# Block 1's gated feed-forward: the up projection's high-weight products taken 512 columns wide, one PSUM bank a tile

## The diff under test

Units up1 to up10 of layers 0 and 1 join the wide ones. Each tile of 128 channels gets a bank of its own: columns 0 to 255 gather `w_hi` times x_hi and `w_lo` times x_hi, columns 256 to 511 gather `w_hi` times x_lo. ACT copies the second half of each bank to E in SBUF (`cross_terms`), DVE adds it to the first half and then scales (`scale_tiles`), and taps, silu and product follow as before, now with silu and product in the bank of tile 0 instead of banks 4 to 7. On ACT, the copies for tiles 0 and 1 come ahead of the next unit's piece 0, those for tiles 2 and 3 behind silu; pieces 1 and 2 are rounded between the last tap of the gate half and silu, pieces 3 and 4 between the second copies and the last tap of the other half.

```diff
--- before.py
+++ after.py
@@ -412,6 +412,7 @@
         xn_ready = sem("xn_ready")
         xs_ready = sem("xs_ready")
         ff_scaled = sem("ff_scaled")
+        ff_cross = sem("ff_cross")
         vec_ready = sem("vec_ready")
         zero_ready = sem("zero_ready")
         max_ready = sem("max_ready")
@@ -549,7 +550,7 @@
         NARROW = {"2vv", "3vv"}
         BY_TOKENS |= NARROW
         SPLIT = BY_CHANNELS | BY_TOKENS | BY_ROWS
-        WIDE = {f"{L}up{j}" for L in (2, 3) for j in range(1, FF_UNITS)}
+        WIDE = {f"{L}up{j}" for L in range(4) for j in range(1, FF_UNITS)}
         AFTER_NORM = {"eq", "odq"} | {f"{L}up0" for L in range(4)} | {"2qr0", "3qr0"}
         FIRST_ROWS = {f"{L}down0" for L in range(4)} | {f"{L}oret0" for L in (2, 3)}
         LAST_ROWS = {f"{L}down{DOWN_UNITS - 1}" for L in range(4)}
@@ -639,6 +640,13 @@
             name = {"m": "norm_mix", "x": "norm_xattn", "f": "norm_ffn"}[key[1]] + ("_g_2" if L >= 2 else "")
             r0 = ROWS[name][0] + 8 * (L % 2)
             return lambda k: vecs[:, r0 + k:r0 + k + 1]
+
+        def up_tile(L, j, q, c):
+
+            name = f"{L}up{j}"
+            if name in WIDE:
+                return bank[B.uses[name, 2 * q + c][0]][:, 0:SEQ]
+            return bank[B.uses[name, q][0]][:, c * SEQ:(c + 1) * SEQ]
 
         def turned_bank(key, k):
 
@@ -1837,23 +1845,33 @@
                 first_unit(f"{L}up0", f"{L}f")
                 r0 = ROWS["ffn_conv"][0] + L * 3 * 2 * FF_TILES + 2 * 2 * FF_TILES
 
+                def cross_terms(j, q):
+
+                    if j == 0:
+                        return
+                    n = L * FF_UNITS + j
+                    if q == 0:
+                        act.wait_ge(ff_scaled, 2 * n)
+                    for c in (2 * q, 2 * q + 1):
+                        key = (f"{L}up{j}", c)
+                        B.wait_full(act, key)
+                        copy(E[:, c, 0:SEQ], bank[B.uses[key][0]][:, SEQ:2 * SEQ]).then_inc(ff_cross, 1)
+
                 def last_tap(j, q):
 
                     n = L * FF_UNITS + j
-                    key = (f"{L}up{j}", q)
-                    b = B.uses[key][0]
                     act.wait_ge(ff_scaled, 2 * n + q + 1)
                     if q == 0 and n >= 2:
                         act.wait_ge(ff_h, n - 1)
                     for c in range(2):
                         row = r0 + q * FF_TILES + 2 * j + c
-                        m = copy(f_y[j % 2][:, 2 * q + c, :], bank[b][:, c * SEQ:(c + 1) * SEQ], scale=vecs[:, row:row + 1])
+                        m = copy(f_y[j % 2][:, 2 * q + c, :], up_tile(L, j, q, c), scale=vecs[:, row:row + 1])
                     m.then_inc(ff_in, 1)
 
                 def silu(j):
 
                     act.wait_ge(ff_conv, L * FF_UNITS + j + 1)
-                    A(bank[4 + j % 2][:, :], f_y[j % 2][:, 0:2, :].rearrange("p a b -> p (a b)"), ACT.Silu).then_inc(ff_act, 1)
+                    A(bank[B.uses[f"{L}up{j}", 0][0]][:, :], f_y[j % 2][:, 0:2, :].rearrange("p a b -> p (a b)"), ACT.Silu).then_inc(ff_act, 1)
 
                 for j in range(FF_UNITS):
                     following = f"{L}up{j + 1}" if j + 1 < FF_UNITS else f"{L}down0"
@@ -1865,12 +1883,17 @@
                         silu(j)
                         round_weights(following, HELD + 1)
                     else:
+                        last = j + 1 == FF_UNITS
+                        cross_terms(j, 0)
+                        round_weights(following, 0, 1)
                         last_tap(j, 0)
-                        round_weights(following, 0, 2)
+                        round_weights(following, 1, HELD - 1)
                         silu(j)
-                        round_weights(following, 2, HELD - 1 if j + 1 == FF_UNITS else HELD)
+                        cross_terms(j, 1)
+                        if not last:
+                            round_weights(following, HELD - 1, HELD + 1)
                         last_tap(j, 1)
-                        round_weights(following, HELD - 1 if j + 1 == FF_UNITS else HELD)
+                        round_weights(following, HELD - 1 if last else HELD + 1)
                     if L == 1:
                         for part in ((0,), (), (1, 2), (3, 4), (5, 6), (7, 8), (9, 10), (11, 12))[j] if j < 8 else ():
                             load_block2(part)
@@ -2429,6 +2452,20 @@
                 v = bank[b][:, :].rearrange("p (a b) -> p a b", a=2)
                 tt(v, v, two(R_b[:, :]), ALU.mult).then_inc(ff_scaled, 1)
 
+            def scale_tiles(L, j, q):
+
+                if j == 0:
+                    return scale_bank((f"{L}up{j}", q))
+                for c in range(2):
+                    dve.wait_ge(ff_cross, 4 * (L * (FF_UNITS - 1) + j - 1) + 2 * q + c + 1)
+                    v = up_tile(L, j, q, c)
+                    tt(v, v, E[:, 2 * q + c, 0:SEQ], ALU.add)
+                drain()
+                for c in range(2):
+                    v = up_tile(L, j, q, c)
+                    m = tt(v, v, R_b[:, :], ALU.mult)
+                m.then_inc(ff_scaled, 1)
+
             def scale_wide(name, cs):
 
                 for c in cs:
@@ -2442,12 +2479,15 @@
                     m = tt(bank[b][:, 0:SEQ], bank[b][:, 0:SEQ], E[:, c, 0:SEQ], ALU.add)
                 m.then_inc(ff_scaled, 1)
 
-            def split_hidden(v, hi, lo, j):
-
+            def split_hidden(b, hi, lo, j):
+
+                v = bank[b][:, :].rearrange("p (a b) -> p a b", a=2)
                 drain()
                 nc.vector.tensor_copy(hi[:, 2 * j:2 * j + 2, :], v)
                 drain()
                 tt(lo[:, 2 * j:2 * j + 2, :], v, hi[:, 2 * j:2 * j + 2, :], ALU.subtract).then_inc(ff_h, 1)
+                drain()
+                nc.vector.tensor_copy(small[:, 22, 1:2], small[:, 23, 1:2]).then_inc(empty[b], 1)
 
             def ffn_conv(L):
                 norm(f"{L}f")
@@ -2456,7 +2496,7 @@
 
                 def earlier_taps(j, q):
 
-                    b, y = B.uses[(f"{L}up{j}", q)][0], f_y[j % 2]
+                    name, y = f"{L}up{j}", f_y[j % 2]
                     dve.wait_ge(ff_in, 2 * (L * FF_UNITS + j) + q + 1)
                     for tap in (1, 0):
                         late = 2 - tap
@@ -2464,25 +2504,28 @@
                             drain()
                         for c in range(2):
                             row = r0 + tap * 2 * FF_TILES + q * FF_TILES + 2 * j + c
-                            m = stt(y[:, 2 * q + c, late:], bank[b][:, c * SEQ:(c + 1) * SEQ - late], vecs[:, row:row + 1],
+                            m = stt(y[:, 2 * q + c, late:], up_tile(L, j, q, c)[:, 0:SEQ - late], vecs[:, row:row + 1],
                                     y[:, 2 * q + c, late:], ALU.mult, ALU.add)
-                    m.then_inc(empty[b], 1)
+                            if tap == 0 and j and (q or c):
+                                m.then_inc(empty[B.uses[name, 2 * q + c][0]], 1)
+                            if tap == 0 and j == 0 and q and c:
+                                m.then_inc(empty[B.uses[name, q][0]], 1)
                     drain()
                     if q == 0:
                         nc.vector.tensor_copy(small[:, 22, 0:1], small[:, 15, 0:1]).then_inc(ff_conv, 1)
 
                 for j in range(FF_UNITS):
-                    scale_bank((f"{L}up{j}", 0))
+                    scale_tiles(L, j, 0)
                     if j == 0:
-                        scale_bank((f"{L}up{j}", 1))
+                        scale_tiles(L, j, 1)
                     earlier_taps(j, 0)
                     if j:
-                        scale_bank((f"{L}up{j}", 1))
+                        scale_tiles(L, j, 1)
                     earlier_taps(j, 1)
                     dve.wait_ge(ff_act, L * FF_UNITS + j + 1)
-                    product = bank[6 + j % 2][:, :]
-                    tt(product, bank[4 + j % 2][:, :], f_y[j % 2][:, 2:4, :].rearrange("p a b -> p (a b)"), ALU.mult)
-                    split_hidden(product.rearrange("p (a b) -> p a b", a=2), f_hi, f_lo, j)
+                    b = B.uses[f"{L}up{j}", 0][0]
+                    tt(bank[b][:, :], bank[b][:, :], f_y[j % 2][:, 2:4, :].rearrange("p a b -> p (a b)"), ALU.mult)
+                    split_hidden(b, f_hi, f_lo, j)
 
             cross(0)
             ffn_conv(0)
```

## The program it belongs to

```python
D_MODEL, SEQ = 1024, 256
D_FF = 256 * ((8 * D_MODEL // 3 + 255) // 256)      # 2816

def causal_dwconv(x, w):
    K = w.shape[0]
    S = x.shape[1]
    xp = jnp.pad(x, ((0, 0), (K - 1, 0), (0, 0)))
    y = xp[:, 0:S] * w[0]
    for j in range(1, K):
        y = y + xp[:, j:j + S] * w[j]
    return y

def conv_ffn(xn, w_up, conv_w, w_down):
    h = causal_dwconv(xn @ w_up, conv_w)            # (256, 1024) @ (1024, 5632), FFN_CONV = 3 taps
    g, u = jnp.split(h, 2, axis=-1)
    return (jax.nn.silu(g) * u) @ w_down
...
    for layer in range(DEPTH):                      # DEPTH = 2
        ...
        h = h + conv_ffn(rmsnorm(h, norm_ffn[layer]), ffn_w_up[layer], ffn_conv[layer], ffn_w_down[layer])
```

## Baseline

| | before |
|---|---|
| time, median of 3 runs | 2053.02 us (2051.0 to 2055.3) |
| profiled execution, time / span | 2050.96 / 2048.9 us |
| PE busy | 2005.5 us (98%), 12383 matmuls |
| PE weight loads busy | 1747.4 us (85%) |
| POOL busy | 1623.5 us (79%) |
| ACT busy | 1088.3 us (53%) |
| DVE busy | 862.1 us (42%) |
| granted clock of TensorE | 0.993 |
| chain that ended last | PE 83%, POOL 6%, DVE 3%, ACT 3% |
| up units of layer 0, 215 to 340 us: PE / DVE / ACT / POOL busy | 125.00 / 78.44 / 79.90 / 111.35 of 125 us |
| up units of layer 2, 1290 to 1400 us: PE / DVE / ACT / POOL busy | 110.00 / 64.67 / 55.91 / 100.51 of 110 us |

### One profiled run, no edit

The page is one execution under the profiler, slowest core; times in us unless marked ns, Lnnn a source line. Parts: engine busy times, 40 slices in busy tenths (PEclk is TensorE's granted clock), DMA queues, the critical chain, the costliest instruction groups (busy, mean ns, idle before and its releaser), DMA issues.

```text
span 2048.9 us, 32354 instructions
## 1 busy us (share of the span) xinstructions
PE 2005.5 (98%) x12383; PEld 1747.4 (85%) x12383; DVE 862.1 (42%) x2020; ACT 1088.3 (53%) x2124; POOL 1623.5 (79%) x1292
## 2 busy tenths in 40 slices
PE   9999999999999999999999989999999999999998
PEld 8798999898888999898778858888987788678886
DVE  4512565066522466082313273553432412644541
ACT  4454666466354566444454585554444544865543
POOL 6595898977495898998899518999997897268997
PEclk9999999999999999999999999999999999999999
DMA  9753555553053675565456605655554467135553
GB/s 306 143 186 123 181 187 176 185 172 103 28 179 123 208 236 185 185 199 171 144 185 193 205 2 165 204 187 185 185 185 145 156 195 230 63 120 174 191 201 108
DMA packets 244272, 343.14 MB, mean 167 GB/s; under 512 B 8820, under 2 KB 172756, under 8 KB 243990
## 3 DMA queue, kind: packets, MB, share of 16 engines
q1 hardware_dynamic: 231832, 330.83, 49.3%
q10 hardware_dynamic: 12285, 10.24, 2.5%
HBM read 336.85 MB, written 4.19 MB: 166 GB/s over the span
## 4 chain that ended last, share of the span: by engine, by line
PE 83%; POOL 6%; DVE 3%; ACT 3%; issue 2%; DMA 1%; POOLq 1%; DVEq 0%; SPq 0%; ACTq 0%
PE bank L774 9%; PE bank L781 9%; PE bank L777 9%; PE bank L796 7%; PE bank L824 7%; PE bank L830 7%; PE bank L827 6%; POOL w_lo L1567 6%; PE bank L854 5%; PE bank L857 5%; PE bank L861 5%; PE bank L801 4%; DVE E L2282 1%; DVE E L2296 1%; DMA ring<-in_w_in 1%
## 5 line engine op out<-in xcount | busy, mean ns | idle before, releaser
L1567 POOL TENSOR_TENSOR w_lo<-ring,w_hi 128x512 fp32r<-128x512 f32 (+1 forms) x1216 | 1577.0, 1316 | 389.0 <-ACT w_hi L1661 351.9
L1661 ACT ACTIVATE w_hi<-ring 128x512 fp32r<-128x512 f32 (+1 forms) x1216 | 757.4, 630 | 790.1 <-PE bank L824 266.9
L774 PE MATMUL bank<-x_pair,w_hi 128*128 128x256 f32 x1504 | 380.2, 285 | 2.0 <-DVE x_pair L2182 1.2
L777 PE MATMUL bank<-x_pair,w_hi 128*128 128x256 f32 x1504 | 377.7, 283 | 0.0
L824 PE MATMUL bank<-w_hi,x_pair 128*128 128x512 f32 (+1 forms) x752 | 299.1, 398 | 2.9 <-issue 1.6
L827 PE MATMUL bank<-w_hi,x_pair 128*128 128x512 f32 (+1 forms) x752 | 293.2, 390 | 0.0
L774 PEld LDWEIGHTS bank<-x_pair,w_hi 128*128 128x128 f32 x1504 | 288.9, 192 | 4.7 <-issue 1.5
L777 PEld LDWEIGHTS bank<-x_pair,w_hi 128*128 128x128 f32 x1504 | 289.1, 192 | 0.4
L781 PE MATMUL bank<-x_pair,w_lo 128*128 128x256 f32 x1504 | 241.8, 283 | 0.0
L830 PE MATMUL bank<-w_lo,x_pair 128*128 128x512 f32 (+1 forms) x752 | 234.6, 393 | 3.0 <-POOL w_lo L1567 2.3
L781 PEld LDWEIGHTS bank<-x_pair,w_lo 128*128 128x128 f32 x1504 | 207.8, 192 | 0.0
(11 more groups left out here) (331 smaller groups left out, 2419.4 us busy)
## 6 DMA issues: line engine op xcount, KB each, us to landing
ring<-in_w_in SPq DMA_DIRECT2D x74, 1024.0 KB, 5.1
ring<-in_ffn_w_up SPq DMA_DIRECT2D x44, 1024.0 KB, 5.1
ring<-in_w_ffn_in SPq DMA_DIRECT2D x44, 1024.0 KB, 5.1
ring<-in_ffn_w_down SPq DMA_DIRECT2D x20, 1024.0 KB, 4.9
ring<-in_w_ffn_out SPq DMA_DIRECT2D x20, 1024.0 KB, 4.9
ring<-in_xattn_wkv SPq DMA_DIRECT2D x16, 1024.0 KB, 5.3
ring<-in_w_o_ret SPq DMA_DIRECT2D x16, 1024.0 KB, 5.0
ring<-in_od_w_in SPq DMA_DIRECT2D x12, 1024.0 KB, 5.1
```

The source lines that it names most:

```text
L774: m = mm(out_, view(w_hi)[:, k, :], x_hi[:, 4 * kh + k, :], start=start, stop=False)
L777: mm(out_, view(w_hi)[:, k, :], x_lo[:, 4 * kh + k, :], start=False, stop=False)
L1567: tt(view(w_lo), src, view(w_hi), ALU.subtract).then_inc(w_lo_ready, 1)
L1661: return A(o, i_, ACT.Copy, **kw)
```

## A guess before measuring

The prediction took a DVE-ACT loop of 12.4 us a unit, over TensorE's 11.2, as the new bound. Losing 9 us in each layer, 18 in all, it gave 2070 us, 8 times in 10 between 2056 and 2080.

## On the chip

| | before | after |
|---|---|---|
| time, median | 2052.07 us (4 runs, 2051.0 to 2055.3) | 2075.73 us (4 runs, 2071.0 to 2077.64) |
| profiled execution, time / span | 2050.96 / 2048.9 us | 2073.90 / 2071.9 us |
| PE instructions / busy | 12383 / 2005.5 us | 11743 / 2016.3 us |
| DVE / ACT / POOL busy | 862.1 / 1088.3 / 1623.5 us | 898.6 / 1099.8 / 1621.7 us |

The account below looks back on a forecast made before the run.

Parts of the forecast that it names:

- TensorE gains 0.036 us a piece, 5.8 us in all.: Block 1's up stages: TensorE goes from 1.44 to 1.40 us a piece, 20 units x 8 pieces x 0.036 = 5.8 us.
- The loop of DVE and ACT is 12.4 us a unit: Block 1's up units: DVE and ACT, waiting on each other, need 12.4 us a unit, over TensorE's 11.2 us.
- The sum of seven steps: DVE and ACT in one up unit: 1.6 + 0.91 + 2.1 + 2.65 + 0.91 + 1.91 + 2.35 = 12.4 us.
- TensorE starves once the four held pieces of weights are used up.: Up stages: rounding stands between the steps on ACT, so TensorE runs out of weights after four held pieces.
- 9 us lost in each layer: Down projection's piece 3 starts at 128 us instead of 119.3: 9 us lost a layer, 18 in all.
- The other side: the slack covers the loop, 2047 us.: Up stages: slack before TensorE covers the loop or steps overlap better; 1.40 us a piece, 2047 us; chance of faster 0.12.
- Both layers alike.: Layers 0 and 1: the same loss of 9 us was taken for each, 18 us in all.

## Looking back

### Why the prediction was right

The measured cause, outright: with the change DVE and ACT hand block 1's up units to and fro in a loop of 12.36 us a unit, longer than the 11.24 us that TensorE needs. The rounding of TensorE's weights stands between the hand-overs on ACT, and so TensorE waits for rounded weights and their remainders. That last step is read from the releasers in the trace (32 waits for remainders in the up stages, none for a bank); no run took the rounding out from between the hand-overs. The kernel became 23.7 us slower (1.0114, interval 1.0095 to 1.0133). Leaving out DVE's additions of the copied halves, with the drain behind them, brought it to 2050.35 us beside 2050.13 of the kernel before; moving only ACT's second copies ahead of silu brought it to 2057.28 us, and that changes no engine's work, only the order. The loop is most of it, 8.9 and 9.9 us of the 11.6 and 14.4 us that the two layers lost in the profiled execution. At the start of each down projection TensorE also waits for a bank, and its granted clock falls to the lower level there.

- *TensorE gains 0.036 us a piece, 5.8 us in all.* Right. Its pace fell from 1.44 to 1.40 us a piece, and with the additions left out the up stages of the two layers were 2.9 and 2.6 us shorter, 5.5 us together. By the Trainium skill (TensorE: Matmul & The Clock Gate, Back-to-back issue gap), the isolated gap between matmuls is N/2.4 + 2.5 ns at the full clock. An estimate by it, 12 x 109 ns against 4 x 216 + 4 x 109 ns, gives 1.31 and 1.30 us a piece; the trace has both paces higher, 1.44 and 1.40 us, and a larger difference, and the trace decides.
- *The loop of DVE and ACT is 12.4 us a unit, added up step by step.* Right: 12.36 us. The sum of seven steps held because each was taken with its hand-over from a trace line (0.91 us for a last tap as DVE sees it), not as the bare duration of an instruction. Two steps were a little shorter than I took them: two plain copies took 0.64 us, not 0.84, and from the start of silu to the end of the second scaling it was 2.55 us, not 2.65. The wait in it that I had named, DVE waiting for copies that stand behind silu, is 0.97 us, and putting those copies ahead of silu brought the loop to 11.33 us. In the Trainium skill (VectorE: DVE Perf Modes, The perf-mode tier table) tensor_tensor with a PSUM operand runs at 1x. The trace agrees as far as it goes: two additions took 0.75 us and two multiplications 0.77 us, so an added operation costs the full price of a first one.
- *TensorE starves once the four held pieces of weights are used up.* Right. It ran undisturbed through the first units; its first wait for POOL's remainder in layer 0 comes at 258.44 us, 30 us after the stage began, and then there are two in a unit. DVE was busy for 88.6 of the stage's 122.8 us and ACT for 77.2: neither is full, and still they set the pace. Less work on ACT did not help where DVE got more: with the copies taken off ACT and the second halves scaled by DVE, the loop was 12.60 us and the time 2080.35 us.
- *9 us lost in each layer, counted to piece 3 of the down projection, 18 in all, 2070 us.* The mechanism was right and the size too small: 23.7 us, which is 2075.73 us, inside the range of 2056 to 2080. As far as the sum went the trace bears it out: counted from the start of the stage, piece 3 starts 8.9 us later than before in layer 0 and 9.9 us in layer 1. What the sum left out lies behind it. Two terms are missing from the sum, and the range was wide enough for both.
- *The first term left out, 2.5 us a layer: a bank.* Silu and product of a unit now lie in the bank of its tile 0, so this bank comes free with a marker behind the subtraction, 2.6 us after the unit's last taps in layer 0. For up10 that is a bank that piece 4 of the down projection needs. TensorE stood idle for it 0.98 us in layer 0 and 1.31 us in layer 1, and by piece 4 the delays were 11.4 and 12.4 us. I had read in the diff that silu and product change their banks, and had not asked who takes that bank next.
- *The second term left out: the granted clock.* Behind the idle time of 2.05 to 2.07 us ahead of piece 3 it fell to 0.50, the lower level, for 3.4 us in layer 0 and 6.8 us in layer 1. In layer 0 this was over before the bank came free and cost nothing more; in layer 1 pieces 4 and 5 took 2.0 us longer. The prediction has no term for the clock. No run took the clock's fall away by itself; its price is read from the distances between starts.
- With silu and product of up10 in SBUF, so that the bank comes free with the last taps, the changed kernel took 2074.77 us, which the runs cannot tell from 2075.73 us. In the traces its two feed-forwards are 0.8 and 2.6 us shorter all the same, with pieces 3 and 4 now at the lower clock. With the copies already ahead of silu, the same edit took the time from 1.0036 to 1.0016 times the kernel before (intervals 1.0022 to 1.0049 and 1.0005 to 1.0027). The idle time for the marker, 1.8 us a layer, was gone there, and the clock stayed up. The same wait and one fall of the clock are also why the kernel without the additions (2050.35 us) only drew level where I expected 4 us of gain: its down stages were 2.2 and 4.6 us longer than before.
- *The other side: the slack covers the loop, 2047 us.* It did not happen; slack covered the first two to three units and no more.
- *Both layers alike.* The prediction took them as one; layer 1 lost 2.9 us more. Of this 1.9 us lies in the down stage, where the clock cost 2.0 us, and 1.0 us in the up stage. The loop is as fast in both layers (12.36 us), but it starts 11.0 us into the stage in layer 1 and 9.7 us in layer 0. Only in layer 1 does ACT issue six loads for block 2 between units 0 and 1, from 715.55 to 718.31 us, and its first copies for DVE start right behind them. That is read from the trace; no run moved the loads.

### What to carry to other kernels

Work moved onto two engines that are each half idle is not free if they pass one unit to and fro: add up the loop, hand-overs included, and compare it with the pace of the bound engine, not the busy shares. If the rounding or loading that feeds the bound engine stands in program order between such hand-overs, the waits in the loop can become its waits, and the order of two instructions (here copies and silu) can be worth most of the loss. When a change puts an intermediate into another buffer, look up who takes that buffer next, above all at the end of the stage. Where TensorE is the bound engine and comes to stand idle, read its granted clock there in the trace too.

### What the runs showed of the hardware

TensorE's granted clock stayed at 1.00 through the many short waits of the up stages (the longest 0.3 us). It fell to 0.50 around waits of about 2 us at the start of the down projections, but not every time: it fell in both layers of the changed kernel (waits of 2.05 and 2.07 us), in one layer only where the copies stand ahead of silu (waits of 1.80 and 1.79 us) and where DVE's additions are left out (1.78 and 1.80 us), and in none where the halves are scaled on DVE (waits of 1.65 and 1.80 us in layer 0, 1.68 and 1.80 us in layer 1). While it was at 0.50, matmuls of 512 columns started 0.42 to 0.43 us apart, against 0.23 us.

The same three steps of DVE on 128x512 float32 (product, cast, subtraction) took 0.70, 0.69 and 0.69 us with the operand in PSUM, and 1.74, 1.36 and 1.62 us where silu and product of up10 lie in SBUF (349.88 to 354.76 us, with the copies ahead of silu). POOL's remainders that started between 349.8 and 354.2 us took up to 1.75 us there, against 1.29 us before. The edit that frees the bank thus has a price of its own, and no run separates it.

For reading a trace: TensorE's loss hardly shows as idle time. The matmuls around a wait carry longer durations and no longer overlap. All idle time put down to POOL's remainders in the up stages is 5.6 us, with the longest wait 0.2 us, while the two up stages grew by 6.0 and 6.9 us over before, and by about 9 us each over the kernel without the additions. The distance between starts shows it: 1.95 us from piece to piece (278.46 to 280.41 us) where 1.40 us is the pace.
